# Routing arithmetic moved from VectorE to GpSimd, and the first expert's rows split in two halves

**Trace summary.** The page is one execution under the profiler, slowest core; times in us unless marked ns, Lnnn a source line. Parts: engine busy times, 40 slices in busy tenths (PEclk is TensorE's granted clock), DMA queues, the critical chain, the costliest instruction groups (busy, mean ns, idle before and its releaser), DMA issues.

```text
span 1391.9 us, 19106 instructions
## 1 busy us (share of the span) xinstructions
PE 1365.2 (98%) x6794; PEld 1135.1 (82%) x6794; DVE 1140.3 (82%) x1197; ACT 1006.8 (72%) x1180; POOL 31.2 (2%) x35
## 2 busy tenths in 40 slices
PE   8999999999999999999999999999999999999996
PEld 7779989988787888888888888888888888888884
DVE  5676655556569999999999999999999989999996
ACT  5665544457548778778877877887787788788775
POOL 1201000000001000000000000000000000000010
PEclk9999999999999999999999999999999999999999
DMA  9467754354479999999999999999999999999960
GB/s 332 164 205 283 281 183 158 133 185 140 163 280 370 393 381 364 390 372 361 385 380 370 357 394 376 365 381 382 366 360 392 365 371 383 377 361 386 386 249 32
DMA packets 180619, 436.93 MB, mean 314 GB/s; under 512 B 4070, under 2 KB 8332, under 8 KB 180572
## 3 DMA queue, kind: packets, MB, share of 16 engines
q1 hardware_dynamic: 176816, 422.74, 82.7%
q0 software_dynamic: 3680, 13.54, 2.7%
q10 hardware_dynamic: 76, 0.02, 0.0%
HBM read 423.18 MB, written 13.11 MB: 313 GB/s over the span
## 4 chain that ended last, share of the span: by engine, by line
PE 91%; DVE 5%; ACT 3%; issue 1%; DMA 0%; SPq 0%; DVEq 0%; ACTq 0%
PE ps L1546 26%; PE ps L1547 26%; PE ps L1548 26%; PE ps L1801 3%; PE ps L1803 3%; PE ps L1802 3%; PE ps L2067 2%; DVE w_lo L922 1%; ACT w_hi L530 1%; DVE w_lo L1416 1%; DVE xt_lo L961 0%; PE ps L1573 0%; PE ps L2041 0%; ACT e L585 0%; DMA h<-in_x 0%
## 5 line engine op out<-in xcount | busy, mean ns | idle before, releaser
L1416 DVE TENSOR_TENSOR w_lo<-ring_a,w_hi 128x1024 fp32r<-128x1024 f32 x384 | 460.0, 1223 | 40.2 <-ACT w_hi L806 30.4
L806 ACT ACTIVATE w_hi<-ring_a 128x1024 fp32r<-128x1024 f32 x384 | 399.9, 1059 | 70.8 <-PE ps L1548 70.7
L1416 DVE TENSOR_TENSOR w_lo<-ring_b,w_hi 128x1024 fp32r<-128x1024 f32 x288 | 345.5, 1224 | 27.5 <-ACT w_hi L806 24.5
L1546 PE MATMUL ps<-w_hi,xg_hi 128*128 128x512 f32 x896 | 356.6, 398 | 2.1 <-DVE w_lo L1416 1.1
L1547 PE MATMUL ps<-w_lo,xg_hi 128*128 128x512 f32 x896 | 353.0, 394 | 0.0
L1548 PE MATMUL ps<-w_hi,xg_lo 128*128 128x512 f32 x896 | 351.6, 392 | 0.0
L806 ACT ACTIVATE w_hi<-ring_b 128x1024 fp32r<-128x1024 f32 x288 | 300.7, 1058 | 54.9 <-PE ps L1548 54.9
L922 DVE TENSOR_TENSOR w_lo<-ring_a,w_hi 128x1024 fp32r<-128x1024 f32 (+2 forms) x119 | 141.7, 1198 | 115.8 <-ACT w_hi L530 115.8
L530 ACT ACTIVATE w_hi<-ring_a 128x1024 fp32r<-128x1024 f32 (+2 forms) x119 | 121.9, 1033 | 130.1 <-PE ps L1803 65.2
L1546 PEld LDWEIGHTS ps<-w_hi,xg_hi 128*128 128x128 f32 x896 | 168.4, 188 | 41.8 <-DVE w_lo L1416 3.1
L1548 PEld LDWEIGHTS ps<-w_hi,xg_lo 128*128 128x128 f32 x896 | 168.3, 188 | 38.0
(11 more groups left out here) (322 smaller groups left out, 1339.8 us busy)
## 6 DMA issues: line engine op xcount, KB each, us to landing
ring_a<-in_moe_wg SPq DMA_DIRECT2D x40, 2048.0 KB, 9.4
ring_a<-in_moe_wu SPq DMA_DIRECT2D x32, 2048.0 KB, 10.0
ring_b<-in_moe_wd SPq DMA_DIRECT2D x32, 2048.0 KB, 9.3
ring_b<-in_moe_wu SPq DMA_DIRECT2D x24, 2048.0 KB, 9.5
ring_a<-in_moe_wd SPq DMA_DIRECT2D x24, 2048.0 KB, 9.2
ring_b<-in_moe_wg SPq DMA_DIRECT2D x16, 2048.0 KB, 11.4
ring_a<-in_ffn_wg SPq DMA_DIRECT2D x5, 2048.0 KB, 9.2
ring_a<-in_ffn_wu SPq DMA_DIRECT2D x5, 2048.0 KB, 7.9
```

Source lines behind the costliest of these rows:

```text
L806: nc.scalar.activation(w_hi[:, (Q1 + q) % NQ, 0:1024], slot(j % RING2)[:, 1024 * k:1024 * k + 1024], ACT.Copy).then_inc(hi_done, 1)
L1416: v.tensor_tensor(w_lo[:, (Q1 + q) % NQ, 0:1024], slot(j % RING2)[:, 1024 * k:1024 * k + 1024], w_hi[:, (Q1 + q) % NQ, 0:1024].bitcast(F32 ...
L1546: pe.matmul(out_, a_hi, w_hi[:, q, c0:c1], start=first, stop=False)
```

**Starting point.**

| what | value |
| --- | --- |
| time, median of three | 1394.62 us |
| the profiled execution: its own time, its span | 1394.02 us, 1391.9 us |
| PE, DVE, ACT, POOL busy in the span | 98%, 82%, 72%, 2% |
| stretch 500 to 600 us: PE, DVE, ACT busy of 100 us | 100.00, 91.67, 82.53 us |
| DVE `w_lo` of 128x1024, mean | 1223 to 1224 ns |
| `row_of` written; the four indirect writes issued | 418.14 us; 419.17 to 424.14 us |
| SyncE issues unit 10, rows of the second expert, unit 11 | 434.58, 435.07, 440.12 us |
| starts of small dependent DVE operations | 410.18, 410.39, 410.60 us |
| 2 MB unit, issue to landing, median | 9.2 to 11.4 us |

**Reference program.**

```python
def _moe(x, router, wg, wu, wd):
    logits = (x @ router).astype(jnp.float32)
    top_val, top_idx = lax.top_k(logits, TOP_K)          # TOP_K = 2
    top_w = jax.nn.softmax(top_val, axis=-1)
    gate = jnp.sum(jax.nn.one_hot(top_idx, N_EXPERTS, dtype=jnp.float32) * top_w[..., None], axis=-2)
    y = jnp.zeros_like(x)
    for e in range(N_EXPERTS):                           # 8
        y = y + gate[..., e:e + 1] * ((jax.nn.silu(x @ wg[e]) * (x @ wu[e])) @ wd[e])
    return y
# h = h + _moe(_rmsnorm(h, norm_ffn_odd), ...);  return _rmsnorm(h, final_norm)
```

**Change tried.** GpSimd computes the gates, the counts of the extra passes, the row numbers and the kept gates, as a chain in which `settle` waits for every result; VectorE keeps `weights`, and the sums that VectorE made with one reduce are chains of additions. The small tensors of the routing lie in `xn` now. For the first expert the gather signals each half of the contraction, ScalarE and VectorE split each half by itself, TensorE waits for a half before the quanta that use it, and a filler of four matmuls behind the gather is taken out.

```diff
+        taken = [0]
+
+        def small(*shape):
+
+            a = taken[0]
+            taken[0] += math.prod(shape)
+            flat_part = xn[:, 1, a:taken[0]]
+            if len(shape) == 2:
+                return flat_part.rearrange("p (a b) -> p a b", a=shape[0])
+            return flat_part.rearrange("p (a b c) -> p a b c", a=shape[0], b=shape[1])
+
+        lg, top, rank, sel, gate, gtmp, place = (small(T, NE) for _ in range(7))
+        cmp1, cmp2 = small(T, NE, NE), small(T, NE, NE)
+        over, wts = small(4, NE), small(T, 4)
+        rows, valid, more = small(T, ITEMS), small(T, ITEMS), small(T, 1)
...
             def load_tokens(n):
 
                 sp.wait_ge(xs_in, 16 * 2 * T)
-                sp.wait_ge(gathered, n)
+                sp.wait_ge(gathered, 2 * n)
...
+            g = nc.gpsimd
+            settled = [0]
+
+            def settle(ins):
+
+                settled[0] += 1
+                ins.then_inc(pool_chain, 1)
+                pool.wait_ge(pool_chain, settled[0])
+
+            def total(dst, parts, op=ALU.add):
+
+                settle(g.tensor_tensor(dst, parts[0], parts[1], op))
+                for part in parts[2:]:
+                    settle(g.tensor_tensor(dst, dst, part, op))
+
+            lower = con("lower8").rearrange("p (a b) -> p a b", a=NE)
+
+            def gates():
+
+                pool.wait_ge(weighted, 1)
+                for n in range(2):
+                    settle(g.tensor_scalar(gtmp[:, :, :], rank[:, :, :], float(n), None, ALU.is_equal))
+                    dst = gate if n == 0 else gtmp
+                    settle(g.tensor_tensor(dst[:, :, :], gtmp[:, :, :], wts[:, :, 2 + n:3 + n].to_broadcast([P, T, NE]), ALU.mult))
+                settle(g.tensor_tensor(gate[:, :, :], gate[:, :, :], gtmp[:, :, :], ALU.add))
+                g.tensor_copy(gate_of[:, :, 0:NE], gate[:, :, :])
+
+            def extras():
+
+                settle(g.tensor_scalar(over[:, 0, :], over[:, 2, :], float(SLOTS), None, ALU.is_gt))
+                o_row = over[:, 0, :].rearrange("p (u b) -> p u b", u=1)
+                settle(g.tensor_tensor(cmp1[:, 0], o_row.to_broadcast([P, NE, NE]), lower, ALU.mult))
+                total(over[:, 1, :], [cmp1[:, 0, :, b] for b in range(NE)])
+                g.tensor_scalar(place[:, :, :], slot_of[:, :, 0:NE], -float(SLOTS), None, ALU.add)
+
+                one = cmp2[:, 0, 0:EXTRA, :]
+                nth = con("iota8")[:, 0:EXTRA].rearrange("p (x u) -> p x u", u=1).to_broadcast([P, EXTRA, NE])
+                settle(g.tensor_tensor(one, over[:, 1, :].rearrange("p (u b) -> p u b", u=1).to_broadcast([P, EXTRA, NE]),
+                                     nth, ALU.subtract))
+                settle(g.tensor_scalar(one, one, 0.0, None, ALU.is_equal))
+                settle(g.tensor_tensor(one, one, o_row.to_broadcast([P, EXTRA, NE]), ALU.mult))
+                total(over[:, 3, 0:EXTRA], [cmp2[:, 0, 0:EXTRA, b] for b in range(NE)])
+                which = con("iota8").rearrange("p (u b) -> p u b", u=1).to_broadcast([P, EXTRA, NE])
+                settle(g.tensor_tensor(cmp2[:, 1, 0:EXTRA, :], one, which, ALU.mult))
+                total(over[0:1, 0, 0:1], [over[0:1, 3, x:x + 1] for x in range(EXTRA)])
+                total(over[:, 2, 0:EXTRA], [cmp2[:, 1, 0:EXTRA, b] for b in range(NE)])
+                g.tensor_copy(active[0:1, 0:1], over[0:1, 0, 0:1])
+                g.tensor_copy(expert[0:1, NE:ITEMS], over[0:1, 2, 0:EXTRA])
+                for src, dst in ((place, slot_of), (gate, gate_of)):
+                    for t in range(T):
+                        row = src[:, t, :].rearrange("p (u b) -> p u b", u=1).to_broadcast([P, EXTRA, NE])
+                        ins = g.tensor_tensor(cmp1[:, t, 0:EXTRA, :], row, one, ALU.mult)
+                    settle(ins)
+                    total(dst[:, :, NE:ITEMS], [cmp1[:, :, 0:EXTRA, b] for b in range(NE)])
+                g.memset(st("JUNK"), 0.0).then_inc(routed, 1)
+
+            def token_rows():
+
+                slots = slot_of[:, :, 0:ITEMS]
+                g.tensor_scalar(valid[:, :, :], slots, 0.0, None, ALU.is_ge)
+                settle(g.tensor_scalar(rows[:, :, :], slots, float(SLOTS), None, ALU.is_lt))
+                settle(g.tensor_tensor(valid[:, :, :], valid[:, :, :], rows[:, :, :], ALU.mult))
+                nth = con("iota")[:, 0:ITEMS].rearrange("p (u n) -> p u n", u=1).to_broadcast([P, T, ITEMS])
+                settle(g.tensor_scalar(rows[:, :, :], nth, float(SLOTS), 1.0, ALU.mult, ALU.add))
+                settle(g.tensor_tensor(rows[:, :, :], rows[:, :, :], slots, ALU.add))
+                used = over[:, 3, 0:EXTRA].rearrange("p (u n) -> p u n", u=1).to_broadcast([P, T, EXTRA])
+                settle(g.tensor_tensor(valid[:, :, NE:ITEMS], valid[:, :, NE:ITEMS], used, ALU.mult))
+                settle(g.tensor_tensor(rows[:, :, :], rows[:, :, :], valid[:, :, :], ALU.mult))
+                places = [rows[:, :, n:n + 1] for n in range(ITEMS)]
+                total(row_f[:, :, 0:1], places)
+                most = row_f[:, :, 1:2]
+                settle(g.tensor_scalar(most, places[0], 0.0, None, ALU.add))
+                for part in places[1:]:
+                    settle(g.tensor_tensor(more, part, most, ALU.subtract))
+                    settle(g.tensor_scalar(more, more, 0.0, None, ALU.max))
+                    settle(g.tensor_tensor(most, most, more, ALU.add))
+                settle(g.tensor_tensor(row_f[:, :, 0:1], row_f[:, :, 0:1], row_f[:, :, 1:2], ALU.subtract))
+                g.tensor_scalar(row_of[:, :, :], row_f[:, :, :], -1.0, None, ALU.add).then_inc(rows_done, 1)
+
+            def kept_gates():
+
+                kept = NE - 1
+                for n in range(2):
+                    settle(g.tensor_tensor(valid[:, :, 0:kept], rows[:, :, 0:kept], row_f[:, :, n:n + 1].to_broadcast(
+                        [P, T, kept]), ALU.subtract))
+                    settle(g.tensor_scalar(valid[:, :, 0:kept], valid[:, :, 0:kept], 0.0, None, ALU.is_equal))
+                    settle(g.tensor_tensor(valid[:, :, 0:kept], valid[:, :, 0:kept], gate_of[:, :, 0:kept], ALU.mult))
+                    total(gate_kept[:, :, n:n + 1], [valid[:, :, m:m + 1] for m in range(kept)])
+
             pool.wait_ge(xn_done, T)
             gains((A["final_norm"], D))
+            pool.wait_ge(picked, 1)
+            gates()
+            extras()
+            token_rows()
+            kept_gates()
+            g.memset(st("LEFT"), 0.0).then_inc(y_stored, 1)
             pool.wait_ge(xs_cleared, 16)
             pool.wait_ge(rows_done, 1)
...
             def gathered_heads(n):
 
-                act.wait_ge(gathered, n + 1)
+                act.wait_ge(gathered, 2 * (n + 1))
                 nc.scalar.activation(xg_hi[:, :, :], ps[:, 0:2, :].rearrange("p b (c s) -> p (b c) s", s=P),
+                                     ACT.Copy).then_inc(xg_head, 2)
+
+            def first_heads(b):
+
+                act.wait_ge(gathered, b + 1)
+                nc.scalar.activation(xg_hi[:, 4 * b:4 * b + 4, :], ps[:, b, :].rearrange("p (c s) -> p c s", s=P),
                                      ACT.Copy).then_inc(xg_head, 1)
 
...
             for q in range(NQ - 1):
                 expert_head(0, q)
-            gathered_heads(0)
+            for b in range(2):
+                first_heads(b)
             copy(st("MARK"), ident[:, 0:1], ACT.Copy).then_inc(y_out, 1)
-            copy(st("LEFT"), ident[:, 0:1], ACT.Copy).then_inc(y_stored, 1)
             for q in range(NQ - 1, AHEAD):
...
+            def weights():
 
                 dve.wait_ge(top_exp, 1)
                 link(v.tensor_scalar(wts[:, :, 2:3], wts[:, :, 1:2], 1.0, None, ALU.add))
                 link(v.reciprocal(wts[:, :, 2:3], wts[:, :, 2:3]))
...
+                v.tensor_tensor(wts[:, :, 3:4], wts[:, :, 1:2], wts[:, :, 2:3], ALU.mult).then_inc(weighted, 1)
...
             def gathered_rests(n):
-                dve.wait_ge(xg_head, n + 1)
+
+                dve.wait_ge(xg_head, 2 * (n + 1))
                 v.tensor_tensor(xg_lo[:, :, :], ps[:, 0:2, :].rearrange("p b (c s) -> p (b c) s", s=P),
-                                xg_hi[:, :, :].bitcast(F32), ALU.subtract).then_inc(xg_rest, 1)
+                                xg_hi[:, :, :].bitcast(F32), ALU.subtract).then_inc(xg_rest, 2)
+
+            def first_rests(b):
+
+                dve.wait_ge(xg_head, b + 1)
+                v.tensor_tensor(xg_lo[:, 4 * b:4 * b + 4, :], ps[:, b, :].rearrange("p (c s) -> p c s", s=P),
+                                xg_hi[:, 4 * b:4 * b + 4, :].bitcast(F32), ALU.subtract).then_inc(xg_rest, 1)
 
...
             choose(0)
-            for q in range(NQ - 1):
+            for q in range(NQ - 2):
                 expert_rest(0, q)
-            gates()
-            gathered_rests(0)
+            first_rests(0)
+            expert_rest(0, NQ - 2)
+            first_rests(1)
             expert_rest(0, NQ - 1)
```

(17 more changed lines are left out.)

**Forecast.** Where the change acts, TensorE was taken to set the pace, busy all the time from 500 to 600 us. Sum: 1394.6 - 4 + 34 + 2, about 1427 us, 8 in 10 between 1407 and 1446.

**Outcome.** Slower: a run takes 2.4% more time than it did.

The changed kernel takes 1427.01 us (median of four, 1425.59 to 1428.01) against 1394.44 us for the kernel before, a ratio of 1.0236 with a 95% interval of 1.0223 to 1.0248. It is 32.6 us slower.

The account below looks back on a forecast made before the run.

Parts of the forecast that it names:

- The exclusion, read from two rows: POOL operations and VectorE's `w_lo`, both on SBUF, exclude each other: `w_lo` took 2.03 us instead of 1.22, POOL 1.74 instead of 0.77.
- mostly waits for one: In the GpSimd chain, each link mostly waits for a `w_lo`, which comes every 1.39 us.
- The count of links: Of some 125 GpSimd operations, 55 to 75 done by 470 us, the rest 0.28 us each, end at 485 to 490.
- Unit 11: Held back in SyncE until the indirect writes land at about 497 us; lands at about 505, while ScalarE wants it at 472.83, less 4.
- TensorE's wait: TensorE stands for some 34 us because unit 11 lands late.
- The gain at the start: First expert: first product 2.6 us sooner, a 1.1 us wait ahead of the fifth quantum gone, smaller gaps; about 4 us.
- A term that was wrong: VectorE, slowed by the GpSimd chain, costs perhaps 2 us more.
- The strongest way to the other side: Links do not wait for `w_lo`: chain takes 35 us, unit 11 in time, 1390.8 us; faster by over 0.2% got 0.11.

**Why the prediction was right.**

It had put the changed kernel at 1427 us, in a range from 1407 to 1446, and the measured 1427.01 us lies there; the mechanism held. That the middle of the range was hit to a microsecond is partly luck: small terms that were wrong cancelled others that were missing.

**The main cause.** The routing became a chain of some 125 dependent operations on GpSimd. Forty of them had to let one of VectorE's subtractions pass (`w_lo`, 1.2 us each), and the first expert's twelfth 2 MB unit of weights, unit 11, and all loads behind it stood in the SyncE queue behind a read that waits for the chain's result: the read of the second expert's rows. TensorE was idle for 32.5 us in one piece. Each half of this was taken away by itself. With VectorE's second operand in PSUM instead of SBUF (its result is then no longer the rest of the rounding, but the work lasts as long), the same chain took 35 us instead of 71 and the kernel 1392.4 us. With the read put behind ten more units, the chain stayed slow and the kernel took 1399.3 us. It needed both: a long chain, and loads that wait for it.

**The exclusion, read from two rows.** The prediction took it from one place early in the trace of before, where a VectorE subtraction took 2.03 us instead of 1.22 and the GpSimd operation behind it 1.74 instead of 0.77, each ending as if it had started when the other stopped. In the changed kernel 40 of the 73 small GpSimd operations up to 470 us take 1.0 to 1.34 us and end just behind a subtraction; the rest, all that come once VectorE stands idle, and all of them where it works from PSUM, take 0.1 to 0.33 us. So each subtraction held up one link, and often another got through before the next: that each link "mostly waits for one", as the prediction had it, is too strong, and its count of 55 to 75 by 470 us, which is more than one link for each 1.39 us, had silently allowed for that. The Trainium skill, "SBUF — State Buffer", section "Who interferes with whom", says that a VectorE instruction with two SBUF inputs contends with a GpSimd instruction that reads SBUF, and that one with at most one SBUF input, outside the two-port modes, does not. Both statements agree with the runs: 71 us of chain with two inputs in SBUF, 35 us with one.

**The count of links.** It was estimated that 55 to 75 of the 125 would be done by 470 us and the rest at 0.28 us each, with the end at 485 to 490. The trace has 73 started by 470 us, 0.28 us for the last 50, and the end at 485.66 us. Unit 11 was put at 505 us, and ScalarE began on it at 503.5; TensorE's wait was put at 34 us and was 32.5.

**The gain at the start.** It was put at 4 us. From the start of the gather to the last product of unit 10, the changed kernel is 4.5 us faster than the one before: 2.8 us at the first product, the rest from two waits on VectorE that are gone (1.1 us and some 0.3). It holds only together with the move: with the routing left on VectorE and the halves alone, the kernel took 1396.8 us, slower than before, since TensorE then met a wait of 5.2 us for the routing on VectorE and came out of it at half the pace.

**A term that was wrong.** 2 us were set aside for VectorE being slowed by the chain and slowing TensorE in turn. It did not happen: between 411 and 469 us the 41 subtractions took 1228 to 1234 ns on average, against 1218 to 1219 with the operand in PSUM, which is less than 1 us in all, and TensorE was busy for all of the 57 us from 411 to 468. GpSimd's operations, 0.2 us of work each, hardly held VectorE up, unlike the one of 1.27 us that the prediction had read.

**Terms that were missing.** After its wait TensorE ran seven matmuls 0.43 us apart instead of 0.23, which is 1.5 us. At the very end VectorE began its next work 2.8 us after ScalarE had started on the output that it needs, instead of 0.6, and the last stretch, from the eighth expert's first product to the end, was 1.9 us longer (142.1 instead of 140.2 us). The profiled spans add up: 1391.9, less 4.5, plus 32.6 of pause (start to start, without the usual spacing), 1.5 of slow matmuls, 1.9 at the end, and 1.0 by which this execution was late before the gather began, is 1424.4 us, the measured span. The 1.0 us is no part of the change: it was there within the first 20 us, and the gather began anywhere between 405.8 and 407.2 us in the profiled runs.

**The strongest way to the other side** was a chain whose links do not wait for VectorE, at 1390.8 us. The run with the PSUM operand is that case: its chain took the foreseen 35 us, and the kernel 1392.4 us, 1.5 us less than the kernel before beside it. So most of the 4 us that should have stayed is not there. Its profiled execution shows VectorE's late start at the end as well (142.0 us for the last stretch), which takes back 1.8 us; but that execution is the fastest of the ten (1390.5 us, the slowest 1394.0), so what the others lost besides is not shown. The sum itself was 0.2 us off: 1394.6 less 4 is 1390.6.

**What to carry to other kernels.**

Before small work is moved to an idle engine, look at what the busy one reads: a stream of VectorE operations with two SBUF inputs makes dependent GpSimd operations wait for it, here 0.75 us a link on average instead of 0.28. Then look at who stands behind the result in a queue: a load that waits for nothing is held up by the waiting read ahead of it, and the slack (here some 20 us of prefetched weights) is spent before anything shows in TensorE's row. A gain in an early stage is to be followed up to the next wait, since a longer wait may cost more than its own length.

**What the runs showed of the hardware.**

- The exclusion is nearly one-sided for short operations: 40 of GpSimd's took 1.0 to 1.34 us instead of 0.2, while VectorE's subtraction went from 1.22 to 1.23 us.
- The indirect writes suffer too. The four were issued in 4.0 us of busy time with VectorE idle or with one operand in PSUM, and in 6.3 us while VectorE subtracted throughout (the run with the read behind unit 20).
- The granted clock after a pause: in the stretch from 468 to 503 us, with TensorE busy for 5.4 of 35 us, it was 0.65 of 2.4 GHz on average, and seven matmuls behind the pause ran at the lower level, 1.2 GHz. After the pause of 5.2 us (halves alone), which stands in a stretch with a mean of 0.81 (408 to 425 us), it was ten; after one of 2.9 us (the read behind unit 20; 0.81 from 536 to 545 us) it was eight, and they began 1.3 us after TensorE had started again. The shorter pauses cost more slow matmuls, so the length of the pause alone does not tell the price.
- VectorE stood for 4.1 to 4.4 us, marked as "issue", ahead of the first operation behind the skipped extra experts, in all four profiles with the routing on GpSimd, and in neither of the two with it on VectorE, where the wait there was 1.9 to 2.0 us for ScalarE's output:

```profile
1409.72 0.69 DVE L1487 TENSOR_TENSOR y_lo<-ps,y_hi 128x512 fp32r<-128x512 f32 x1 [4.17 <-issue]
```

It comes with the shorter VectorE program. The DMA records hold a candidate: in each of the four traces a fourth 8 KB packet of instructions (queue q14) arrives in the last microseconds before this operation, ending 0.9 to 1.0 us ahead of it (at 1408.8 us in the changed kernel, where the operation starts at 1409.72). With the routing on VectorE there are three, and the last has ended by the time that ScalarE's output comes. No run isolates this, and the cause stays open.
